# One state product in place of six score tiles in the mLSTM heads of a hybrid decoder layer

## The edit

With the state C of the first six key tiles (the ones all queries see whole), scaled to the maximum at the last key of those tiles, a query's contribution from them is its own vector times exp(m_past - m) times C. So scores and decays are computed for only two tiles. C is summed in two groups, six tiles and two tiles, in two parts of one bank; ScalarE copies the first part out, and VectorE joins the two for the state output. The order of the head changes: the maximum's transposes and the keys' transposes come ahead of the gate rows, the mLSTM values come after the second projection chunk, and the two maps' halo maxima are transposed and spread together.

```diff
@@ tensor: scores, values, state @@
-                for i, (t0, t1) in enumerate(PARTS):
-                    for t in range(t0, t1):
-                        mm = pe.matmul(out[:, (t - t0) * NQ:(t - t0 + 1) * NQ], kt_m[:, h, t * P:(t + 1) * P],
-                                       q_m[:, h, Q0:OWN], start=True, stop=True)
+                for t in range(NEAR):
+                    pe.matmul(out[:, t * NQ:(t + 1) * NQ], kt_m[:, h, (FREE_TILES + t) * P:(FREE_TILES + t + 1) * P],
+                              q_m[:, h, Q0:OWN], start=True, stop=True)
...
                 pe.wait_ge(*V.after("p_m", h))
+                pe.wait_ge(*V.after("q_int", h))
+                pe.wait_ge(*A.after("c_past", h))
-                for t in range(NKT):
-                    mm = pe.matmul(bank("mnum", h)[:, Q0:OWN], v_m[:, t, h, 0:DH], p_m[:, t, :], start=(t == 0), stop=(t == NKT - 1))
+                pe.matmul(out, c_past[:, 0:DH], q_int[:], start=True, stop=False)
+                for t in range(NEAR):
+                    mm = pe.matmul(out, v_m[:, FREE_TILES + t, h, 0:DH], p_m[:, t, :], start=False, stop=(t == NEAR - 1))
...
-                for t in range(NKT):
-                    mm = pe.matmul(out[:, 0:DH + 1], wk[:, t, :], v_m[:, t, h, :], start=(t == 0), stop=(t == NKT - 1))
+                for t in range(FREE_TILES):
+                    pe.matmul(out[:, 0:DH + 1], wk[:, t, :], v_m[:, t, h, :], start=(t == 0), stop=(t == FREE_TILES - 1))
+                for t in range(FREE_TILES, NKT):
+                    mm = pe.matmul(out[:, 2 * DH:3 * DH + 1], wk[:, t, :], v_m[:, t, h, :], start=(t == FREE_TILES), stop=(t == NKT - 1))
@@ tensor: halo maxima @@
                 for m in range(2):
-                    pe.transpose(out[:, m * P:(m + 1) * P], mx[:, m, 0:P], ident)
-                    tr = pe.transpose(out[0:HALO, (2 + m) * P:(3 + m) * P], mx[:, m, P:NQ], ident)
+                    pe.transpose(out[:, m * P:(m + 1) * P], mx[:, m * P:(m + 1) * P], ident)
+                pe.transpose(out[0:2 * HALO, 2 * P:3 * P], mx[:, 2 * P:2 * NQ], ident)
...
                     pe.matmul(out[:, m * NQ:m * NQ + P], ones[:], diag[:, m, :], start=True, stop=True)
-                    mm = pe.matmul(out[:, m * NQ + P:(m + 1) * NQ], ones[0:HALO, :], diag_t[:, m, :], start=True, stop=True)
+                late = out[:, 0:2 * NQ].rearrange("p (m q) -> p m q", m=2)[:, :, P:NQ]
+                pe.matmul(late, ones[0:2 * HALO, :], diag_t[:], start=True, stop=True)
@@ tensor: order of a head @@
                 fill()
-                rows("gate1", h)
                 diff_max(h)
                 state_of(h)
+                rows("gate1", h)
+                diff_max_all(h)
+                state_sum(h)
                 turn_rows("gate1", h)
-                mlstm_values(h)
-                diff_max_all(h)
                 if last:
                     memory_rows()
                     sample_join()
-                state_sum(h)
-                (sample_keys, sample_scores, sample_turn, memory_join)[h]()
+                else:
+                    (sample_keys, sample_scores, sample_turn)[h]()
                 fill()
+                mlstm_values(h)
+                if last:
+                    memory_join()
@@ scalar @@
-                for t in range(NKT):
-                    src = neg_m[:, h, Q0:OWN] if t < FREE_TILES else dec_w[:, t, :]
-                    act.activation(dec_w[:, t, :], src, ACT.Exp, bias=a_col[:, t, h:h + 1])
+                for t in range(NEAR):
+                    act.activation(dec_w[:, t, :], dec_w[:, t, :], ACT.Exp, bias=a_col[:, FREE_TILES + t, h:h + 1])
...
+                act.wait_ge(*T.after("C", h))
+                act.activation(c_past[:], bank("C", h)[:, 0:DH + 1], ACT.Copy)
                 act.wait_ge(*V.after("dall", h))
                 act.activation(s_t[:], s_t[:], ACT.Exp)
-                act.wait_ge(*T.after("C", h))
-                act.activation(C_out[:, h, :], bank("C", h)[:, 0:DH + 1], ACT.Copy)
@@ vector @@
-                dve.tensor_tensor(halves_m[:], p_m[:, 0:4, :], p_m[:, 4:8, :], ALU.add)
-                dve.tensor_tensor(halves_m[:, 0:2, :], halves_m[:, 0:2, :], halves_m[:, 2:4, :], ALU.add)
-                dve.tensor_tensor(p_m_sum[:], halves_m[:, 0, :], halves_m[:, 1, :], ALU.add)
+                dve.tensor_tensor(q_int[:], q_m[:, h, Q0:OWN], inter_q[:, h, :], ALU.mult)
+                dve.tensor_tensor(p_m_sum[:], p_m[:, 0, :], p_m[:, 1, :], ALU.add)
...
+            def memory_sum(h):
+                dve.scalar_tensor_tensor(out=p_m_sum[:], in0=q_int[:], scalar=c_past[:, DH:DH + 1], in1=p_m_sum[:], op0=ALU.mult, op1=ALU.add)
+                dve.scalar_tensor_tensor(out=C_out[:, h, :], in0=c_past[:], scalar=inter_q[:, h, NQ - 1:NQ], in1=bank("C", h)[:, 2 * DH:3 * DH + 1], op0=ALU.mult, op1=ALU.add)
...
                 diff_diag(h)
                 key_weights(h)
+                diff_shift(h)
+                memory_sum(h)
                 ada_cols("gate1", h)
-                diff_shift(h)
...
+                diff_sum(h)
                 mlstm_out(h)
...
-                diff_sum(h)
```

More of the change, by code:

```diff
@@ L29 @@
 FREE_TILES = NKT - 1 - -(-HALO // P)
+NEAR = NKT - FREE_TILES
 PARTS = ((0, 3), (3, FREE_TILES), (FREE_TILES, NKT))
@@ L218, in build @@
     a_cols = sb("a_cols", [DEC_T, H])
-    m_rows = sb("m_rows", [H, 2, OWN])
+    m_all = sb("m_rows", [H, 2, OWN + 1])
+    m_rows = m_all[:, :, 0:OWN]
     kv_s = sb("kv_s", [P, KV_TILES, DEC_T])
@@ L270, in build @@
     late = [reg_h_at, reg_h_end]
-    neg_m = at_region(late, "neg_m", [P, H, OWN])
+    neg_m = at_region(late, "neg_m", [P, H, OWN + 1])
     exp_m = at_region(late, "exp_m", [P, H, OWN])
@@ L278, in build @@
     sq_b = at_region(late, "sq_b", [P, H, OWN])
-    dec_w = at_region(late, "dec_w", [P, NKT, NQ])
-    p_m = at_region(late, "p_m", [P, NKT, NQ])
+    dec_w = at_region(late, "dec_w", [P, NEAR, NQ])
+    p_m = at_region(late, "p_m", [P, NEAR, NQ])
+    m_past = at_region(late, "m_past", [P, H])
+    inter_q = at_region(late, "inter_q", [P, H, NQ])
+    q_int = at_region(late, "q_int", [P, NQ])
+    c_past = at_region(late, "c_past", [P, DH + 1])
     s_t = at_region(late, "s_t", [P, NKT, 2, NQ])
-    mx = at_region(late, "mx", [P, 2, NQ])
+    mx = at_region(late, "mx", [P, 2 * NQ])
     wk = at_region(late, "wk", [P, NKT, DH])
@@ L295, in build @@
     mk_tok = at_region(late, "mk_tok", [DEC_T, H, DH])
-    halves_m = at_region(late, "halves_m", [P, NKT // 2, NQ])
     mq_max = at_region(late, "mq_max", [P, 2])
-    mt_max = at_region(late, "mt_max", [HALO, 2])
+    mt_max = at_region(late, "mt_max", [2 * HALO, 1])
     diag = at_region(late, "diag", [P, 2, P])
-    diag_t = at_region(late, "diag_t", [HALO, 2, HALO])
+    diag_t = at_region(late, "diag_t", [2 * HALO, 2, HALO])
     late = [reg_s_at, reg_s_end]
@@ L369, in reader @@
             return A if name[1] in ("if", "kv") else V
-        return A if name[0] in ("if", "bc", "own", "C", "dsum", "sk", "ss", "st", "wo", "down", "lam", "rs", "mnorm", "dvs",
+        return A if name[0] in ("if", "bc", "own", "dsum", "sk", "ss", "st", "wo", "down", "lam", "rs", "mnorm", "dvs",
                                "dnorm", "y1_norm", "x1_norm", "y2_norm") else V
@@ L518, in store @@
                 sp.dma_start(dst, src).then_inc(stored, 16)
-            sp.wait_ge(*A.after("C", H - 1))
+            sp.wait_ge(*V.after("C", H - 1))
             store(o_C, C_out[:])
@@ L559, in _ @@
             pool.wait_ge(*A.after("dvs"))
-            for dst, src in ((o_kvs[:, Z_DK:KV_TILES], kv_s[:, Z_DK:KV_TILES]), (o_k, kt_d[:, :, SEQ - ROWS:SEQ]), (o_v, v_d[:, NKT - 1, :, :]), (o_m, m_rows[:])):
+            for dst, src in ((o_kvs[:, Z_DK:KV_TILES], kv_s[:, Z_DK:KV_TILES]), (o_k, kt_d[:, :, SEQ - ROWS:SEQ]), (o_v, v_d[:, NKT - 1, :, :]), (o_m, m_rows)):
                 pool.dma_start(dst, src).then_inc(kv_stored, 16)
@@ L879, in _ @@
                     pe.wait_ge(*freed("bc", h))
-                pe.matmul(bank("bc", h)[:, 0:2 * OWN], sel_row[:, h, :], m_rows[:].rearrange("r a t -> r (a t)"),
+                pe.matmul(bank("bc", h)[:, 0:2 * OWN + 1], sel_row[:, h, :], m_all[:].rearrange("r a t -> r (a t)")[:, 0:2 * OWN + 1],
                                  start=True, stop=True).then_inc(*T.step("bc", h))
@@ L894, in mlstm_scores @@
                 pe.wait_ge(*A.after("own", "mq", h // 2))
-                for i, (t0, t1) in enumerate(PARTS):
[L896 to L899, removed]
-                    for t in range(t0, t1):
-                        mm = pe.matmul(out[:, (t - t0) * NQ:(t - t0 + 1) * NQ], kt_m[:, h, t * P:(t + 1) * P],
-                                       q_m[:, h, Q0:OWN], start=True, stop=True)
[L903 to L906, removed]
+                product("ms", h)
+                if reused("ms", h):
+                    pe.wait_ge(*freed("ms", h))
+                out = bank("ms", h)
+                for t in range(NEAR):
```

(66 more changed lines are left out.)

6 lines of the change are left out of this document (3 added, 3 removed).

## What the kernel has to compute

```python
def step(carry, blk):                      # mLSTM, chunk after chunk
    C, n, m = carry
    F = jnp.cumsum(fb, axis=1)
    a = ib - F
    m_t = F + jnp.maximum(m[:, None, :], lax.cummax(a, axis=1))
    logD = jnp.where(causal, F[:, :, None, :] + a[:, None, :, :] - m_t[:, :, None, :], -jnp.inf)
    s = jnp.einsum('bthd,bshd->btsh', qb, kb) * jnp.exp(logD)
    inter = jnp.exp(F + m[:, None, :] - m_t)
    num = jnp.einsum('btsh,bshv->bthv', s, vb) + inter[..., None] * jnp.einsum('bhvd,bthd->bthv', C, qb)
    den = jnp.sum(s, axis=2) + inter * jnp.einsum('bhd,bthd->bth', n, qb)
    h = num / jnp.maximum(jnp.abs(den), jnp.exp(-m_t))[..., None]
    w_end = jnp.exp(F_end[:, None, :] + a - m_end[:, None, :])
    C_new = decay[..., None, None] * C + jnp.einsum('bsh,bshv,bshd->bhvd', w_end, vb, kb)

def diff_attend(q1, q2, k1, k2, v, mask, lam):
    a = jax.nn.softmax(s1, axis=-1) - lam * jax.nn.softmax(s2, axis=-1)
    return jnp.einsum('bhqk,bkhv->bqhv', a.astype(v.dtype), v)
```

## Where the time went without the edit

| what | value |
|---|---|
| time, median of 3 runs | 567.68 us (567.07 to 569.37) |
| the profiled execution's own time | 568.67 us |
| its span (slowest core) | 567.1 us |
| spans of the 8 cores | 559.4 to 567.1 us |
| TensorE busy | 537.2 us, 95% |
| VectorE busy | 273.9 us, 48% |
| ScalarE busy | 150.3 us, 27% |
| chain that ended last | PE 86%, DMA 4%, DVE 4%, issue 3%, ACT 2% |
| the four heads | 277.5 to 391 us of the span, with the norm tail; each some 27 us |

### One profiled run, no edit

One profiled execution on the slowest core, in us unless ns is written; L12 is line 12 of the kernel. 1 busy time (PEld: TensorE's weight loads), 2 busy tenths in 40 slices (PEclk: granted clock), 3 DMA queues, 4 the chain that ended last, 5 costly groups with the idle time before them and its releaser, 6 DMA issues.

```text
span 567.1 us, 10451 instructions; the slowest of 8 cores (559.4 to 567.1 us)
## 1 busy us (share of the span) xinstructions
PE 537.2 (95%) x3844; PEld 465.0 (82%) x3844; DVE 273.9 (48%) x648; ACT 150.3 (27%) x353; POOL 28.3 (5%) x23
## 2 busy tenths in 40 slices
PE   6699989999999999999999999999896999999995
PEld 5367657776788678889988888879896999999995
DVE  2346467949665136731665665653404334443004
ACT  2245602422300300003542424236226211112001
POOL 0100425000000000005000000000000000000000
PEclk9899989999999999999999999998997999999998
DMA  6988074340321014228953445334865598888871
GB/s 187 225 238 285 10 222 154 113 180 1 150 75 67 8 65 159 75 74 291 311 181 137 178 159 202 127 131 158 287 226 187 177 322 295 282 281 289 291 259 40
DMA packets 17873, 100.64 MB, mean 177 GB/s; under 512 B 2824, under 2 KB 3228, under 8 KB 7840
## 3 DMA queue, kind: packets, MB, share of 16 engines
q1 hardware_dynamic: 17088, 97.84, 51.3%
q0 software_dynamic: 720, 2.12, 1.3%
q10 hardware_dynamic: 16, 0.02, 0.0%
HBM read 98.30 MB, written 1.67 MB: 176 GB/s over the span
## 4 chain that ended last, share of the span: by engine, by line
PE 86%; DMA 4%; DVE 4%; issue 3%; ACT 2%; DVEq 0%; SPq 0%; ACTq 0%
PE ps L575 25%; PE ps L690 15%; PE ps L1254 7%; PE ps L728 5%; PE ps L729 5%; PE ps L730 5%; DMA w_raw<-weights 4%; PE ps L602 4%; PE ps L1032 3%; PE ps L1226 2%; PE ps L991 1%; PE ps L901 1%; PE ps L915 1%; PE ps L1185 1%; PE ps L633 1%
## 5 line engine op out<-in xcount | busy, mean ns | idle before, releaser
L575 PE MATMUL ps<-h,w_raw 128*128 128x134 f32 x640 | 73.5, 277 | 0.0
L575 PEld LDWEIGHTS ps<-h,w_raw 128*128 128x128 f32 x640 | 73.4, 189 | 0.0
L575 PE MATMUL ps<-ho,w_raw 128*128 128x134 f32 x448 | 56.0, 284 | 0.0
L575 PEld LDWEIGHTS ps<-ho,w_raw 128*128 128x128 f32 x448 | 54.1, 194 | 0.9 <-issue 0.5
L729 PE MATMUL ps<-w_raw_lo,x_hi 128*128 128x512 f32 x128 | 50.4, 393 | 0.0
L1629 DVE SCALAR_TENSOR_TENSOR ada_part<-w_raw,vec,ada_part 128x256 f32<-128x256 f32 x112 | 48.7, 508 | 0.1
L690 PE MATMUL ps<-x_hi,w_hi 128*128 128x512 f32 x128 | 44.5, 429 | 2.2 <-ACT x_hi L1305 2.1
L690 PE MATMUL ps<-x_lo,w_hi 128*128 128x512 f32 x128 | 40.3, 404 | 1.2 <-DVE x_lo L1649 1.2
L690 PE MATMUL ps<-x_hi,w_lo 128*128 128x512 f32 x128 | 41.0, 402 | 0.0
L1254 PE MATMUL ps<-g_ff,w_raw 128*128 128x134 f32 x352 | 40.4, 277 | 0.0
L1254 PEld LDWEIGHTS ps<-g_ff,w_raw 128*128 128x128 f32 x352 | 40.3, 190 | 0.0
(11 more groups left out here) (344 smaller groups left out, 825.0 us busy)
## 6 DMA issues: line engine op xcount, KB each, us to landing
w_raw<-weights SPq DMA_DIRECT2D x85, 1024.0 KB, 6.6
x<-x_prefix SPq DMA_DIRECT2D x8, 514.0 KB, 7.7
w_raw<-weights SPq DMA_DIRECT2D x4, 512.0 KB, 6.2
xo<-x_own SPq DMA_DIRECT2D x1, 536.0 KB, 7.1
y<-y SPq DMA_DIRECT2D x2, 268.0 KB, 2.3
state<-state_C POOLq DMA_DIRECT2D x1, 512.0 KB, 12.2
C_prompt<-C_out SPq DMA_DIRECT2D x1, 258.0 KB, 6.5
C_sample<-C_outs SPq DMA_DIRECT2D x1, 258.0 KB, 6.9
```

The source lines that it names most:

```text
L575: mm = pe.matmul(out, w[:, k, :], rhs[:, k, :], start=(k == 0), stop=(k == kt - 1), skip_group_check=True)
```

## Timing with the edit

Faster: a run takes 1.1% less time than it did.

The changed kernel takes 562.12 us (median of 4 runs, 560.03 to 563.12) against 567.68 us before (3 runs, 567.07 to 569.37): ratio of the means 0.9891, 95% interval 0.9848 to 0.9934, so 6.2 us less. A fourth run of the kernel before took 590.66 us, with the cores of one die slowed down, and such slow runs are left out of every comparison here. The forecast was 558.1 us, between 555.0 and 562.0; its gain of 9.6 us was too large.

The account below looks back on a forecast made before the run. The prediction took TensorE to bound the four heads: 12.7 us of products saved, less 4.4 us of new waits, plus 1.3 us of old idle time closed, gives 9.6 us off, so 558.1 us, between 555.0 and 562.0.

Parts of the forecast that it names:

- TensorE is the bound in the heads: Four heads: TensorE busy 27.08 of 27.10 us in the second, so removed products shorten the time, less new waits.
- a side remark: Heads: key weights come only some 2 us earlier, after VectorE's shorter mLSTM part.
- The products' terms of the sum: Each head on TensorE: scores save 1.48 us, values 1.19, halo parts 0.5; 3.2 us a head, 12.7 in four.
- halo parts: Each head: one halo product with the ones, the halo transpose and a shorter spread save 0.5 us, an estimate.
- The idle time: New TensorE waits per head: 0.6 us for the maximum, 0.6 for key weights and diagonals; 4.4 us in all.
- old idle time: Heads: about 1.3 us of present TensorE idle time closes, as the exponentials and their sum get more lead.
- The copy of the past state lands under the second projection chunk: Each head: past state is copied out during the second projection chunk, so the late values don't wait.
- The other side: VectorE's maximum-to-key-weights chain makes TensorE wait over 3.3 us a head: 568.5 us; chances 0.05 within 0.5%, 0.02 slower.

Follow-up runs that it names:

- its setup part alone added: Kernel before with rows and their broadcast one wider, past's maximum and weights computed on ScalarE but unused; start 154.3 us, heads 82.4 and 24.3 us.

## Afterwards

### Why the prediction was wrong

The main cause of what was measured: the four heads got 10.5 us shorter on every core, from 82.4 + 24.3 to 75.7 + 20.5 us, because TensorE had 11.6 us less work in them (104.62 to 92.98 us on core 3) and only 1.1 us more idle time there. Part of this was lost ahead of the heads, in a stretch whose instructions did not change: the one up to the first value tile, in which TensorE waits for weights, got about 2 us longer (153.7 to 155.4 us in the first pair of profiles, 153.1 to 155.4 in a pair on one chip). It was longer in every profile of a shorter program; why is open. In the median core of the timed runs that leaves 8.6 us (565.1 to 556.5 us) on one chip and 8.3 us (565.2 to 556.9) on another; the slowest of eight cores, which is what counts, gained 6.2 us in the first measurement and came to 0.9836 and 0.9899 of the time in two more. Had the whole 10.5 us come off, the time would have been 557.2 us, well inside the forecast range.

Point by point:

- TensorE is the bound in the heads, so "products taken away there come off the end, less whatever new waits open up". This is the step that failed: it took every stretch outside the heads as fixed. The stretch up to the first value tile took 152.8 to 154.3 us, as the median of the cores, in five profiles of longer programs (10,427 to 10,460 instructions: the kernel before twice, its setup part alone added, its new order alone, the change with fifty idle products appended). It took 155.3 to 158.0 us in six profiles of shorter ones (10,246 to 10,307 instructions: the change three times, two variants of it, the kernel before with products left out). The two groups keep their order on each of the three chips known. Appending fifty products at the very end of the changed kernel brought the stretch from 155.4 to 158.0 back to 152.8 us, in one profile. TensorE's waits for weights in it follow: 2.7 to 4.7 us in the first group's medians, 5.8 to 8.2 in the second's.
- The same step is also too simple inside the heads, though that did not cause the miss. With four score and five value products a head left out and VectorE's part as it was, 6.6 us should have come off the stretch of three heads, and it took 85.0 us where it had 82.4: TensorE waited 1.3 to 1.6 us in each of three heads for the diagonals of the maxima, and its granted clock fell to 1.2 GHz behind 21 of these 24 waits, 1.6 us for each 3.4 us at that level. At full clock it would have been some 80.0 us, an estimate from one core. The change gained more because it also took six tiles' weighting and two of the folds off VectorE between the maximum and the diagonals; in the same new order the wait for the diagonals was 1.8 to 1.95 us in each of the first three heads with this work and 0.42 us at most without it. The prediction had this only as a side remark.
- The products' terms of the sum held. Scores 1.98 us a head became 0.64 (1.34 less, 1.48 forecast); values 1.90 became 0.67 (1.23 less, 1.19 forecast); halo parts about 0.4 less (0.5 forecast). In all TensorE lost 11.6 us of work, where 12.7 were forecast.
- The idle time came out smaller than forecast and more than made up for it, which is luck. In the second head they were 0.58, 0.42 and 0.20 us, as forecast (0.6 + 0.6), but over the four heads, on core 3, 3.2 us and not 4.4, with 0.2 us in the last; and 2.1 us of old idle time closed, where 1.3 were forecast. So the heads were to save 9.6 us and saved 10.5.
- "The copy of the past state lands under the second projection chunk": it ended 4.6 us before it was needed.
- The other side, VectorE's chain leaving TensorE waiting so long that the gain is lost, did not come in the change, but did in its neighbours: with the new order and without the state the kernel took 577.0 us, 0.9% more than before, at 1.6 us of waiting for the diagonals a head.

What each part brings: the new order alone (with the joint halo maxima) costs 4.4 us in the heads (82.4 + 24.3 to 87.3 + 23.8) and more on some cores, over a third of it the clock. The state with the old order gets 74.9 us at full clock, less than the 75.7 of the whole, but on five of its eight cores the first three heads lose 1.6 us to the clock, and on five the last one does. It took 564.5 us against 562.5 for the whole change on one chip, a difference within the spread of the runs. By the head stretches, the order earns its place by keeping the clock up, not by hiding more work. VectorE's side work moved behind the key weights took another 1.1 us off the heads.

Open: why the loads of the start end later in a shorter program. The edit that undid it shares nothing with the start but the program's length (and what follows from that, such as where things lie in memory); which of these it is was not tried. That the fetching of instructions is at fault isn't shown: the instruction queue 8 moved 32 packets in the kernel before and 31 in the changed one, but 31 also with the new order alone, whose start was not longer (154.2 us). The page "Runtime: NRT & Kernel Launch" of the Trainium skill says under "Instruction fetch mechanics" that engines stream their programs in blocks and that the cost of a block's end is mostly hidden; by that the length should not matter at the start, and the measured 2 us or so differ from it, if fetching is the way.

Open too: what brings the clock down. In the heads the drops stand behind waits for the diagonals, but the length of the wait does not order them: 11 of 24 waits of 1.8 to 1.95 us were followed by one, 21 of 24 of 1.3 to 1.6 us, 5 of 8 of 0.8 us with the state in the old order, none of 8 of 0.9 us or so in the last head of the new order alone, and of those of 0.5 us 5 of 8 in the last head and none of 16 in the first and third. The changed kernel, with 0.58 and 0.42 us, had none. Ahead of the heads the clock fell on some cores although TensorE had waited for nothing in the 10 us before. No run varied a wait alone.

### What to carry to other kernels

Before counting products taken from a busy engine as gain, look at what the second engine has to do between the two points where the first one needs it: here most of the same products were worth about 2.4 of 6.6 us at full clock, and nothing once the clock fell, until VectorE's part shrank with them. Mark the stages of a kernel by the first start of their lines on every core, before and after; where the touched stages agree to a tenth and the total does not, the rest is elsewhere, and it can be in code that nobody edited. Look at the granted clock of each stage before you judge an order of instructions: here two orders differed by 0.8 us at full clock, and a single drop cost 1.6 us.

### What the runs showed of the hardware

- An unchanged stretch of 150 us went with the length of the program: 152.8 to 154.3 us in five profiles with 10,427 instructions or more, 155.3 to 158.0 us in six with 10,307 or fewer. What links the two is open.
- The head stretches repeat to 0.1 us over eight cores, three profiles and at least two chips (75.7 us), as long as no clock drop falls into them. A drop in the heads lasted 3.4 us at 1.2 GHz and cost 1.6 us (some of those with the products left out lasted 6.8 us), and with the state in the old order five of eight cores had it at the same place of the head.
- The clock also fell with TensorE busy without a break: on core 3 of the changed kernel it was at 0.50 from 261.8 to 265.2 us, with no wait in the 10 us before and a group of products over 4 rows just ahead.
- Fifty f32 products of 8 columns behind the last norm took 18.76 us, 0.38 us each (two records of 0.19 us), at a mean granted clock of 0.58.
